# Second block's input product on TensorE: seven products of quarters in place of eight, and its modulation weights brought as halves through one ring place

**Trace summary.** One profiled execution on the slowest core, in us unless ns is written; L12 is line 12 of the kernel. 1 busy time (PEld: TensorE's weight loads), 2 busy tenths in 40 slices (PEclk: granted clock), 3 DMA queues, 4 the chain that ended last, 5 costly groups with the idle time before them and its releaser, 6 DMA issues.

```text
span 3419.8 us, 67514 instructions
## 1 busy us (share of the span) xinstructions
PE 3148.4 (92%) x31278; PEld 2723.8 (80%) x31278; DVE 1497.6 (44%) x2300; ACT 543.4 (16%) x1011; POOL 900.9 (26%) x545
## 2 busy tenths in 40 slices
PE   5999999998999999999996888887899999999998
PEld 4877887877878888444785777677889999999998
DVE  4745365464447511333534666667334432113111
ACT  1012102020210211100002344333110000000001
POOL 1000000000000010000000121112447797777774
PEclk8998999998999999999997999999999999999999
DMA  7955387764336553333772000000436654444443
GB/s 275 409 219 197 133 328 280 307 247 172 124 136 255 200 194 123 148 148 141 264 296 112 8 9 10 7 7 6 159 126 232 237 217 162 167 170 161 161 163 109
DMA packets 52571, 582.97 MB, mean 170 GB/s; under 512 B 6931, under 2 KB 9297, under 8 KB 10433
## 3 DMA queue, kind: packets, MB, share of 16 engines
q1 hardware_dynamic: 34352, 465.06, 35.9%
q0 software_dynamic: 17936, 113.59, 8.6%
HBM read 576.52 MB, written 2.10 MB: 169 GB/s over the span
## 4 chain that ended last, share of the span: by engine, by line
PE 75%; DVE 10%; DMA 7%; ACT 3%; issue 3%; POOL 1%; SPq 0%; ACTq 0%; DVEq 0%; POOLq 0%
PE PS L1599 24%; PE PS L366 14%; PE PS L1548 10%; PE PS L664 6%; DMA ring<-in_w_second_dram 3%; DMA ring<-in_w_vec_dram 2%; PE PS L409 2%; PE PS L1767 1%; PE PS L1780 1%; PE PS L363 1%; DVE ring L201 1%; PE PS L1616 1%; DMA ring<-in_w_start_dram 1%; PE PS L1558 1%; PE PS L1812 1%
## 5 line engine op out<-in xcount | busy, mean ns | idle before, releaser
L366 PE MATMUL PS<-H,ring 128*128 128x256 f32 x2944 | 668.8, 386 | 7.0 <-ACT H L694 7.0
L366 PEld LDWEIGHTS PS<-H,ring 128*128 128x128 f32 x2944 | 562.1, 193 | 94.9 <-issue 17.6
L1548 PE MATMUL PS<-H,ring 128*128 128x256 f32 (+2 forms) x1344 | 403.1, 462 | 5.7 <-DMA ring<-in_w_second_dram 5.5
L1599 PE MATMUL PS<-H,ring 128*128 128x128 f32 x3424 | 404.0, 275 | 2.2 <-DMA ring<-in_w_second_dram 2.2
L1599 PEld LDWEIGHTS PS<-H,ring 128*128 128x128 f32 x3424 | 394.2, 192 | 3.0 <-DMA ring<-in_w_second_dram 2.6
L1548 PEld LDWEIGHTS PS<-H,ring 128*128 128x128 f32 (+1 forms) x1344 | 254.1, 190 | 155.0 <-issue 124.7
L2224 DVE TENSOR_TENSOR W<-W,PS 128x256 f32<-128x256 f32 x58 | 24.4, 421 | 679.9 <-ACT W L1925 679.8
L1599 PE MATMUL PS<-H,W 128*128 128x128 f32 x2624 | 316.5, 276 | 5.3 <-POOL W L1451 4.6
L1599 PEld LDWEIGHTS PS<-H,W 128*128 128x128 f32 x2624 | 305.3, 193 | 6.0 <-POOL W L1451 5.0
L319 POOL DMA_DIRECT2D ring<-in_w_vec_dram x75 | 39.8, 530 | 919.9 <-DVE ring L880 780.8
L1446 POOL TENSOR_TENSOR W<-ring 128x1024 f32<-128x1024 f32 (+1 forms) x74 | 179.6, 2427 | 264.6 <-PE PS L1599 147.9
(11 more groups left out here) (473 smaller groups left out, 4380.4 us busy)
## 6 DMA issues: line engine op xcount, KB each, us to landing
ring<-in_w_second_dram SPq DMA_DIRECT2D x121, 2048.0 KB, 7.7
ring<-in_w_first_dram SPq DMA_DIRECT2D x68, 2048.0 KB, 7.7
ring<-in_w_vec_dram POOLq DMA_DIRECT2D x75, 1024.0 KB, 7.6
ring<-in_w_start_dram SPq DMA_DIRECT2D x16, 2048.0 KB, 15.5
H<-in_w_vec_dram POOLq DMA_DIRECT2D x21, 1024.0 KB, 7.9
Pj<-in_w_aside_dram SPq DMA_DIRECT2D x8, 2048.0 KB, 11.2
ring<-in_w_second_dram SPq DMA_DIRECT2D x9, 1536.0 KB, 7.1
Pj<-in_x_dram SPq DMA_DIRECT2D x1, 2048.0 KB, 10.6
```

The source lines that it names most:

```text
L366: mm = pe.matmul(PS[:, t % 2, half * T:(half + 1) * T], ring[:, t % 2, k, half * P:(half + 1) * P], hT[:, k, :], start=(k == 0), stop=(k = ...
L1548: mm = pe.matmul(PS[0:cols, bank(q, half), 0:width], ring[:, q % RING].rearrange("p k n -> p (k n)")[:, k * 2 * cols + half * cols:k * 2 * ...
L1599: mm = pe.matmul(regions(bank2, r), w[:, k * P:(k + 1) * P], m[:, k, :], start=(first and k == 0 and r // 4 not in opened), stop=(last and ...
```

**Timings so far.**

| what | value |
|---|---|
| median of 3 executions | 3434.14 us (3432.41 to 3436.14) |
| span of the profiled execution | 3419.8 us |
| TensorE busy | 3148.4 us, 92% of the span |
| VectorE busy | 1497.6 us, 44% |
| ScalarE busy | 543.4 us, 16% |
| GpSimd busy | 900.9 us, 26% |
| DMA | 582.97 MB, mean 170 GB/s |
| the input product of the second block in the profiled span | from 1378.96 us to 1817.87 us |

**Task.**

```python
def second_block(x, c, ctx, c_ctx, w_mod, b_mod, norm_mix, w_in, ...):
    ...
        sh1, sc1, ga1, sh2, sc2, ga2 = adaln(c, w_mod[i], b_mod[i])     # silu(c) @ w_mod + b_mod
        csh1, csc1, cga1, csh2, csc2, cga2 = adaln(c_ctx[None, :], w_mod[i], b_mod[i])
        px = modulate(rms_norm_2(x, norm_mix[i]), sh1, sc1) @ w_in[i]
        pc = modulate(rms_norm_2(xc, norm_mix[i]), csh1, csc1) @ w_in[i]
        ...conv3(pc[..., :RW_COLS], rw_shift[i])...
        ...conv3(px[..., :RW_COLS], rw_shift[i])...
        yx = jnp.concatenate([yx_rw, short_conv_mix(px, conv_w[i], grid_conv3), fourier_mix(px)], axis=-1) @ w_out[i]
        x = x + ga1 * yx
        x = x + ga2 * ffn(modulate(rms_norm_2(x, norm_ffn[i]), sh2, sc2), w_gate[i], w_up[i], w_down[i])
```

**Patch.** All tiles of w_in but the first, the ninth (192 columns) and the tenth are stored as quarters (two halves of rows by two of columns) and computed as seven products of quarters: for a wide tile on 8 matmuls of 256 columns each, for a narrow one on 8 matmuls of 128 columns each, that is 56 matmuls instead of 32 of twice the columns. GpSimd makes four sums of quarters of the weights per tile, with one set of results (S_in); VectorE makes the sums of the right side once for the wide tiles and once for the narrow ones. A result now has seven regions, in four banks (wide) or two (narrow); ScalarE copies one region out, VectorE adds the others in four operations and applies the taps to the sum in SBUF. The w_in tiles use two places of the ring. The third takes the 24 modulation tiles as 48 halves of 1 MB, in two half places: four beside each of the first nine w_in tiles, two beside each of the next six, none beside the last seven. Their loads are issued by the same queue as the tiles, in program order.

```diff
-VEC0 = [0, 64, 96]
+VEC0 = [0, 64, 96, 144]
+
+
+def half_place(i):
+
+    return i % 3 if i < VEC0[1] else (i - VEC0[1]) % 2
+
+
+def half_turn(i):
+
+    return len([m for m in range(i + 1) if half_place(m) == half_place(i)])
...
-NFIRST2 = NMOD1
-NVEC2 = 24
-NLATE2 = NMOD2 - NFIRST2 - NVEC2
+NLATE2 = 8
+BESIDE_TILE = [4] * 9 + [2] * 6 + [0] * 7
...
-    vec = [("w_mod_2", 0, TW * j, KC, TW) for j in range(NFIRST2, NMOD2)]
-    tiles = []
-    for n, c0 in enumerate(WIN2):
-        tiles += [("w_in_2", 0, c0, KC, 2 * LORA if c0 == WD0 else TW), vec[n]]
-    tiles += vec[NIN2:NVEC2]
+    vec = [("w_mod_2", 0, TW * j, KC, TW) for j in range(NMOD2 - NLATE2, NMOD2)]
+    tiles = [("w_in_2", 0, c0, KC, 2 * LORA if c0 == WD0 else TW) for c0 in WIN2]
     for j in range(NOUT):
...
-        tiles += [(name, 0, TW * j, KC, TW) for name in ("w_gate_2", "w_up_2")] + vec[NVEC2 + j:NVEC2 + j + 1]
+        tiles += [(name, 0, TW * j, KC, TW) for name in ("w_gate_2", "w_up_2")] + vec[j:j + 1]
...
+NWIDE = 9
+SEVENS = Q_IN[1:NWIDE - 1] + Q_IN[NWIDE + 1:] + Q_OUT[1:] + Q_FF[1:] + Q_DN
+NSI = SEVENS.index(Q_OUT[1])
+SLOT = [q % 2 if q < NIN2 else (q - NIN2) % RING for q in range(len(SECOND))]
+LOADS = [SLOT[0:q + 1].count(SLOT[q]) for q in range(len(SECOND))]
+BEFORE2 = [max([m for m in range(q) if SLOT[m] == SLOT[q]], default=None) for q in range(len(SECOND))]
...
-        return 2 * (PRODUCT[q] % 2) + half
+        return (4 if q < NIN2 else 2) * (PRODUCT[q] % 2) + half
...
-    SEVENS = Q_OUT[1:] + Q_FF[1:] + Q_DN
     place = {q: n for n, q in enumerate(SEVENS)}
+    S_in = flat(W[:, 16:28, :]).rearrange("p (n a) -> p n a", n=3)
+    T_wide = [*(Pj[:, 32 + 8 * n:40 + 8 * n, :] for n in range(3)), W[:, 0:8, :]]
+    T_half = [h2[:, 4 * n:4 * n + 4, 0:T].rearrange("p k (b t) -> p k b t", t=P) for n in range(4)]
+    c_wide, c_half = Pj[:, 56:60, :], flat(Pj[:, 56:58, :]).rearrange("p (r t) -> p r t", t=P)
+    side = lambda j, s: h2[:, 8 * j:8 * j + 8, s * T:s * T + T]
+    side_half = lambda j, s: h2[:, 8 * j:8 * j + 8, T + s * P:T + s * P + P].rearrange("p (k b) t -> p k b t", b=2)
+    half_loaded = [S("open1_loaded"), S("open2_loaded")]
+
+    def half_count(i):
+
+        return 16 * len(range(1 + half_place(i), NMOD1, RING)) + 16 * ((i - VEC0[2]) // 2 + 1)
+
+    def half_slot(i):
+        n = half_place(i)
+        return flat(ring[:, 2])[:, n * D:(n + 1) * D]
+
+    def in_regions(n, wide, a, b=None, by=1):
+
+        r = PS[:, 4 * n:4 * n + 4, :].rearrange("p b (r t) -> p (b r) t", t=T if wide else P)
+        return r[:, a, :] if b is None else r[:, a:b:by, :]
+
+    def in_result(n):
+
+        return c_wide if n < NWIDE else c_half if n < 14 else flat(Pj[:, 14 + 2 * n:16 + 2 * n, :]).rearrange("p (r t) -> p r t", t=P)
...
+        def halves(first, count):
+            for i in range(VEC0[2] + first, VEC0[2] + first + count):
+                sp.wait_ge(vec_done.sem, vec_done.at(NL, i - VEC0[2] - 1))
+                sp.dma_start(half_slot(i), A["w_vec"][i]).then_inc(half_loaded[half_place(i)].sem, 16)
         for q, (_, _, _, nk, wide) in enumerate(SECOND):
             if q == Q_OUT[0]:
                 sp.wait_ge(S("p_y").sem, S("p_y").at(NP2, 0))
-            if q < RING:
+            before = BEFORE2[q]
+            if q < 2:
                 sp.wait_ge(tiles_done.sem, NL * tiles_done.per + tiles_done.start - (q == 0))
-                sp.wait_ge(vec_done.sem, vec_done.at(NL, 0))
-            elif q - RING in Q_VEC:
-                sp.wait_ge(vec_done.sem, summed(q - RING))
-            else:
-                sp.wait_ge(tiles_done.sem, multiplied(q - RING))
-            sp.dma_start(ring[:, q % RING].rearrange("p k n -> p (k n)")[:, 0:nk * wide], A["w_second"][q][:, 0:nk * wide]).then_inc(load[q % RING].sem, 16)
+            elif before in Q_VEC:
+                sp.wait_ge(vec_done.sem, summed(before))
+            elif before is not None:
+                sp.wait_ge(tiles_done.sem, multiplied(before))
+            sp.dma_start(ring[:, SLOT[q]].rearrange("p k n -> p (k n)")[:, 0:nk * wide], A["w_second"][q][:, 0:nk * wide]).then_inc(load[SLOT[q]].sem, 16)
+            if 0 < q < NIN2:
+                halves(sum(BESIDE_TILE[0:q - 1]), BESIDE_TILE[q - 1])
...
+        sums = S("ff_sum")
+        pool.wait_ge(S("h_scaled_2").sem, S("h_scaled_2").start + KC)
+        for n, q in enumerate(SEVENS[0:NSI]):
+            pool.wait_ge(load[SLOT[q]].sem, loaded(q))
+            sums.inc(pool.tensor_tensor(quarter(q, 2), quarter(q, 0), quarter(q, 2), ALU.subtract))
+            if n:
+                pool.wait_ge(tiles_done.sem, multiplied(SEVENS[n - 1]))
+            pool.wait_ge(sums.sem, sums.start + 4 * n + 1)
+            sums.inc(pool.tensor_tensor(S_in[:, 1], quarter(q, 3), quarter(q, 2), ALU.subtract))
+            pool.wait_ge(sums.sem, sums.start + 4 * n + 2)
+            sums.inc(pool.tensor_tensor(S_in[:, 0], S_in[:, 1], quarter(q, 0), ALU.add))
+            sums.inc(pool.tensor_tensor(S_in[:, 2], quarter(q, 1), S_in[:, 1], ALU.subtract))
...
+        def seven_in(q, n, wide, order):
+
+            m_, t = place[q], T_wide if wide else T_half
+            own, at = (side, lambda a, k: a[:, k, :]) if wide else (side_half, lambda a, k: a[:, k // 2, k % 2, :])
+            plan = {0: (quarter(q, 0), own(0, 0), 0), 1: (quarter(q, 1), own(1, 0), 0), 6: (quarter(q, 3), t[3], 0),
+                    4: (quarter(q, 2), t[2], 1), 2: (S_in[:, 1], t[1], 2), 3: (S_in[:, 0], t[0], 3), 5: (S_in[:, 2], own(1, 1), 4)}
+            opened, per = set(), 2 if wide else 4
+            for r in order:
+                w, m, after = plan[r]
+                if r == order[3 if wide else 2]:
+                    need(S("in_t"), 1 if wide else 2)
+                if after:
+                    need(S("ff_sum"), 4 * m_ + after)
+                for k in range(8):
+                    mm = pe.matmul(in_regions(n % 2, wide, r), w[:, k * P:(k + 1) * P], at(m, k), start=(k == 0 and r // per not in opened),
+                                   stop=(k == 7), skip_group_check=True)
+                    opened.add(r // per)
+            mm.then_inc(tiles_done.sem, 1)
+
         for n, q in enumerate(Q_IN):
             if n == 0:
                 continue
             ready(q)
-            if n <= 8:
-                product(q, lambda k: h2[:, k, :], 2 * T, LORA if n == 8 else P)
+            if n == 1:
+                pe.wait_ge(evac[0].sem, NL * evac[0].per + evac[0].start)
+            if n == NWIDE - 1:
+                product(q, lambda k: h2[:, k, :], 2 * T, LORA)
+            elif n == NWIDE:
+                product(q, lambda k: h2[:, k, T:2 * T], T)
             else:
-                product(q, lambda k: h2[:, k, T:2 * T], T)
+                seven_in(q, n, n < NWIDE, (0, 1, 5, 3, 4, 2, 6) if n == 1 else (0, 1, 6, 4, 2, 3, 5))
...
-        for i, q in enumerate(Q_IN[14:]):
+        for n, q in enumerate(Q_IN):
+            if q not in place:
+                continue
             act.wait_ge(tiles_done.sem, multiplied(q))
-            n = 42 + 2 * i
-            f(Pj[:, n:n + 2, :], PS[:, bank(q):bank(q) + 2, 0:T], ACT.Copy).then_inc(read_sig(q).sem, 1)
+            if 1 < n < 14:
+                need(S("in_conv"), n - 1 if n < NWIDE else n - 3)
+            do(f(in_result(n)[:, 3, :], in_regions(n % 2, n < NWIDE, 0), ACT.Copy), S("ff_first"))
...
+            v.wait_ge(load[SLOT[q]].sem, loaded(q))
+            vector_sums(v, ring, SLOT[q], crow3[:, 0, :], lambda half: mod2[:, 80 + 2 * n + half, 0:1]).then_inc(vec_done.sem, 1)
+
+        summed_halves = [VEC0[2]]
+
+        def halves_to(count):
+
+            while summed_halves[0] < VEC0[2] + count:
+                i = summed_halves[0]
+                summed_halves[0] += 1
+                v.wait_ge(half_loaded[half_place(i)].sem, half_count(i))
+                w = half_slot(i)
+                v.scalar_tensor_tensor(w, w, 1.0, crow2[:, 0, :], ALU.mult, ALU.mult, accum_out=mod2[:, i - 64, 0:1]).then_inc(vec_done.sem, 1)
+
+        def sums_of(own, t, done):
+
+            t1, t2, t3, t4 = [t[n] for n in range(4)]
+            do(v.tensor_tensor(t1, own(0, 1), own(0, 0), ALU.subtract))
+            do(v.tensor_tensor(t3, own(1, 1), own(0, 1), ALU.subtract))
+            settle()
+            do(v.tensor_tensor(t2, own(1, 1), t1, ALU.subtract))
+            settle()
+            do(v.tensor_tensor(t4, own(1, 0), t2, ALU.subtract), done)
+
+        def in_sums(n, q, wide):
+
+            c = in_result(n)
+            r = lambda a, b=None, by=1: in_regions(n % 2, wide, a, b, by)
+            width = T if wide else P
+            need(S("ff_first"), place[q] + 1)
+            do(v.tensor_tensor(c[:, 0:4:3, :], c[:, 3, :].unsqueeze(1).to_broadcast([P, 2, width]), r(1, 3), ALU.add))
+            settle()
+            do(v.tensor_tensor(c[:, 1:3, :], c[:, 3, :].unsqueeze(1).to_broadcast([P, 2, width]), r(3, 5), ALU.add))
+            settle()
```

(77 more changed lines are left out.)

4 lines of the change are left out of this document (2 added, 2 removed).

**After the run.** About level: a run takes 0.31% less time than it did.

The kernel after takes 3422.45 us (median of 13, 3417.05 to 3427.88) against 3433.59 us for the kernel before on the same chips (median of 13): a ratio of 0.9969, with a 95% interval of 0.9960 to 0.9977. It is faster by 11 us, where 47 us were forecast, and it lies above the stated range (3376 to 3405 us).

A forecast was written before the change was run, and what follows sets the result against it. TensorE was taken to bound the input product's stage, almost all its matmuls. Gains of 21 + 19 + 6 + 9 less a hole of 8 made 47 us, so 3388 us was predicted, range 3376 to 3405 us.

The forecast's parts named there:

- Matmul time: Input product on TensorE: seven wide tiles give back 3.0 us each, 21 us; twelve narrow tiles give back 19 us.
- The tail behind the last tile: End of the input product: shrinks to one copy, four additions and a small sum, about 3 us instead of 12.7, another 9.
- The holes in the narrow part: Thirteen narrow tiles of the input product lasted 189 us, some 6 us more than their matmuls; these 6 us come back.
- A hole of 8 us at the step to the narrow tiles: Step from wide to narrow tiles: loads queue behind halves waiting for VectorE, which also makes new right sums; costs 8 us.
- GpSimd's four sums: Sums of weights per w_in tile: 9.7 us a tile, hidden under matmuls of 24.5 and 12.5 us.
- VectorE's work for a wide tile: Input product: about 3 us of additions, 4.5 us of taps, four modulation sums of 2.3 us; 17 us of 24.5.
- The sum for the stage: All terms of the input product's stage together: 21 + 19 + 6 + 9 - 8 = 47 us gained.
- The gain of the stage taken as the gain of the program: Whole program: the stage's 47 us taken as the program's gain, giving 3388 us, with no term for the rest.
- the way to the slower side: Loads issued late behind halves: TensorE waits 3 us and more at twenty tiles, 60 us go, about 3447 us; slower 0.04.

**Why the forecast of 47 us met a gain of 11 us.**

**The main cause.** The input product lost half of its gain because VectorE and GpSimd held each other up: of the 36 us that the forecast was off, 24 to 27 us were lost this way in the stage, and some 9 us outside it (below). Before the change the taps (the three-tap mix over tokens) read their tile from PSUM, and GpSimd did nothing in this stage. After it the taps read SBUF with both operands, beside GpSimd's sums of weights that also read SBUF. Two taps that take 1.53 us while GpSimd is idle took 5.47 us beside its sums; a modulation sum that takes 2.29 us took up to 4.44 us. With GpSimd's sums cut to one column (the rest of them left out), and all else kept, VectorE's same instructions were busy 212 us in the stage instead of 282 us, the stage took 403.3 us instead of 431.4 us, and the time fell from 3422 to 3397 us. With the sums whole and only the taps moved back to PSUM by a copy of ScalarE, the stage took 411.2 us and the time was 3401 us.

This is what the Trainium skill says (SBUF — State Buffer, section Who interferes with whom): a VectorE instruction with two SBUF inputs contends with a GpSimd instruction that reads SBUF, one with at most one SBUF input outside the two-port modes does not. This case's traces agree on both halves: 0.65 us a tap in the mean from PSUM, with and without GpSimd beside it, and 1.31 us from SBUF beside it. But the count of operands is not all: the multiplication ahead of the taps reads one tensor, also from SBUF now, and took 0.95 us in the mean beside GpSimd's sums, 0.44 us when these were one column long. No run shows in which mode it ran.

**How a VectorE with idle time left came to cost TensorE time.** VectorE was busy 282 of 431 us, so its share of the stage shows no bottleneck. In the wide tiles the link is the queue of loads: the halves of the modulation tiles wait there until VectorE frees their place, and the load of the next w_in tile stood behind them; it was issued 16 us after its place was free, in a tile of 24.4 us. With the load put ahead of the late halves, and VectorE as slow as ever (288 us busy), the stage fell by 19.5 us to 411.9 us. In the narrow tiles that have halves beside them this did not help: a tile there is 12.5 us of matmuls, and VectorE itself is the limit, busy for 49.1 of 50 us between 1670 and 1720 us of the kernel after. With GpSimd's sums on one column it was busy for 31.7 of 50 us in a like stretch (1661 to 1711 us), and TensorE for all 50.

**Step by step.**

- Matmul time, to fall by 21 us in seven wide and 19 us in twelve narrow tiles: right. A wide tile took 24.44 us against 24.5 us forecast, narrow ones without halves beside them about 12.5 us. With GpSimd's sums on one column, TensorE's busy time in the stage was 391.7 us against 433.1 us before, 41 us less.
- The tail behind the last tile, 12.7 us, to shrink to about 3 us: right. It took 2.6 us.
- The holes in the narrow part, 6 us, to go: right for the ring by itself. With the halves brought through the third place and no seven products, the last twelve tiles ran in one piece of 167.7 us, and the stage gained 15.8 us. In the whole change holes came back there, two of them of 4.9 us, by VectorE's delay.
- A hole of 8 us at the step to the narrow tiles: right, 8.7 us.
- GpSimd's four sums, 9.7 us a tile, hidden under 24.5 us and 12.5 us: nearly right. They took 10.5 us in the mean, but up to 14 us from first to last in a narrow tile, and TensorE waited 0.5 us for them.
- VectorE's work for a wide tile, 17 us of 24.5 us: this step failed. It added up the durations of a stage in which GpSimd was idle. The profile of the tile shows 22.1 us busy of 26 us. From it follow the holes of 0.4 to 2.4 us ahead of a wide tile (seven took 180.2 us where 171.5 us were expected, and 169.2 us without the delay) and narrow tiles with halves at some 15 us in place of 12.5 us.
- The sum for the stage, 451.5 less 47, about 404.5 us: with GpSimd's sums on one column the stage took 403.3 us. All terms of the stage but the contention were thus near their size.
- The gain of the stage taken as the gain of the program: this step failed too. Nothing was set down for the rest of the program, but with the stage 48 us shorter (GpSimd's sums on one column) the time fell by 38 us only, and the whole change lost some 9 us outside the stage.
- What was named as the way to the slower side, loads issued too late behind the halves, is what happened, but at 24 to 27 us of the stage rather than 60 us. It was given as an unlikely case, though the taps that read SBUF and the sums of GpSimd that would bring it about stood in the diff.

**What stays open.** The stage gained 20.1 and 22.8 us in two profiles, the timed gain is 11 to 14 us. Some 9 us more were lost elsewhere. With GpSimd's sums on one column 10 us were lost in this way, with the taps from PSUM 5 us; with the halves through the third place alone the time gained 21 us and the stage 16 us. In five profiles with seven products in the stage its first matmul started at 1381 to 1388 us, in three without them at 1377 to 1380 us, and the part between the Fourier product and the output product took 606.6 to 620.0 us against 600.8 to 613.6 us. The ranges of the second measure overlap, and part of its spread goes with TensorE's granted clock (0.93 and 0.94 in the two shortest, 0.91 to 0.92 in the others). The code of neither part was changed, and no experiment isolated a reason: the cause stays open. This loss is also why the whole change (3422 us) came out slower than the halves through the third place alone (3413 us), though its stage was 4 to 7 us shorter.

**What to carry to other kernels.**

When work moves onto GpSimd, look at every VectorE instruction that will run beside it: here those with two operands in SBUF took up to 3.6 times as long, and a multiplication with its one tensor in SBUF was held up too; a result that was read from PSUM before is better still read from there, or the two engines kept apart in time. Take durations for a sum from a stretch in which the same neighbours are busy. In a queue of loads shared by two streams, no load should stand behind a wait of the other stream that ends later than its own.

**What the runs showed of the hardware.**

- A tap of 510 columns took 0.75 us from PSUM and up to 2.73 us from SBUF beside a GpSimd sum of 1024 columns; a modulation sum of 2048 columns took 2.29 us alone and up to 4.48 us beside one. GpSimd's sums stretched too, from 2.35 us to 4.46 us, beside two-operand instructions of VectorE.
- A hole of TensorE can cost more than its length. Behind the hole of 8.7 us the first 64 matmul records of the narrow tile took 9.38 us, at a granted clock of 0.78; the same 64 took 7.31 us in the next tile, at 1.00. The rows of the kernel after, and below them the two stretches with PEclk as the third number from the end:

```profile
1645.48 9.38 PE L1628 MATMUL PS<-H,ring 128*128 128x128 f32 x64 [8.72 <-DMA ring<-in_w_second_dram]
...
1661.06 7.31 PE L1628 MATMUL PS<-H,ring 128*128 128x128 f32 x64
```

```profile
1645.50:1654.70 9.20, 9.20 (x65) 9.20 (x66) 6.59 (x7) 0.00 (x0) 8.97 (x3) 0.78 1.01 430
1661.10:1668.20 7.10, 7.10 (x66) 7.10 (x65) 6.35 (x7) 0.28 (x1) 6.88 (x4) 1.00 0.84 298
```

Not every hole does this: behind one of 2.36 us the first 32 records of a wide tile took 7.17 us, behind one of 2.20 us 8.86 us, at a granted clock of 0.80. The matmuls of the whole stage took 10 us more than in the kernel with GpSimd's sums on one column; how much of this is the clock behind holes was not measured apart.
